# One core: finer waits before a head's scores, and another order of copies and coefficients at the end of the first norm

### What is the reference?

```python
def mlstm_chunkwise(q, k, v, i_pre, f_pre):        # 4 heads, chunks of 64
    def step(carry, inp):
        C, n, m = carry
        ...
        s = jnp.einsum('bhtd,bhsd->bhts', qb, kb) * w_intra
        num = (jnp.einsum('bhts,bhsv->bhtv', s, vb)
               + w_inter[..., None] * jnp.einsum('bhtd,bhdv->bhtv', qb, C))
        den = jnp.sum(s, -1) + w_inter * jnp.einsum('bhtd,bhd->bht', qb, n)
        h = num / jnp.maximum(jnp.abs(den), jnp.exp(-m_t))[..., None]
        ...
        C = decay[..., None, None] * C + jnp.einsum('bhsd,bhsv->bhdv', wk, vb)
...
# in token_mixer: h is scaled by the root mean square of its 256 values
    h = h * lax.rsqrt(jnp.mean(h * h, -1, keepdims=True) + RMS_EPS)

# the layer
        mix = token_mixer(x, ...)
        x = layer_norm(ALPHA * x + mix, ln1_g[l], ln1_b[l])
        ffn = moe(x, ...)          # 64 experts, 8 of each token; router scores = sigmoid(x @ w_router)
        ple = jax.nn.sigmoid(x @ w_pg[l] + b_pg[l]) * (p[l] @ w_p[l])
        x = layer_norm(ALPHA * x + ffn + ple, ln2_g[l], ln2_b[l])
```

### Which lines change?

Three edits: ScalarE makes the first three embedding copies one after the other ahead of the centring of tile 3; VectorE makes the fourth tile's coefficients ahead of tile 2's gain and offset; TensorE waits, before each write to a bank of a head's inputs, for the square of that bank alone.

```diff
@@ scalar engine, end of the first norm
                 if t:
                     centre(t - 1, rstd2, off2, 0)
-            embedding(0)
+            for n in range(3):
+                embedding(n)
             centre(3, rstd2, off2, 0)
-            embedding(1)
-            embedding(2)
             x1_high(0)
             x1_high(1)
             hi_split(1, R + 16, S)
@@ vector engine, projection "out"
                     chunk(0)
                     chunk(1)
+                    coefficients(3, mv2, rstd2, off2, 0)
                     gain_and_offset(2, x1_left)
-                    coefficients(3, mv2, rstd2, off2, 0)
                     gain_and_offset(3, x1_left)
@@ tensor engine, head_inputs(h)
                     pe.wait_ge(rsum_read, GG)
-                else:
-                    pe.wait_ge(num_read, NT * h)
+
+                def bank_read(t):
+                    if h:
+                        pe.wait_ge(num_read, NT * (h - 1) + t + 1)
+
+                bank_read(0)
                 for t in range(NT):
                     at = slice(t * P, (t + 1) * P)
                     ins = mm(aux[:, 0, at], kT[:, at], qT[:, at], start=True, stop=True)
                 ins.then_inc(a_done, 1)
+                bank_read(1)
                 mm(aux[:, 1, :], sel[:, h, :], u_row[:, :], start=True, stop=True).then_inc(a_done, 1)
+                bank_read(2)
                 mm(aux[:, 2, :], sel[:, h, :], win_row[:, :], start=True, stop=True).then_inc(a_done, 1)
+                bank_read(3)
                 for t in range(NT):
                     at = slice(t * P, (t + 1) * P)
                     ins = nc.tensor.transpose(aux[:, 3, at], kT[:, at], ident[:, :])
```

### Where does the old version spend its time?

The page is one execution under the profiler, slowest core; times in us unless marked ns, Lnnn a source line. Parts: engine busy times, 40 slices in busy tenths (PEclk is TensorE's granted clock), DMA queues, the critical chain, the costliest instruction groups (busy, mean ns, idle before and its releaser), DMA issues.

```text
span 1338.4 us, 17341 instructions
## 1 busy us (share of the span) xinstructions
PE 1283.0 (96%) x6101; PEld 1045.0 (78%) x6101; DVE 942.8 (70%) x1071; ACT 753.3 (56%) x720; POOL 329.7 (25%) x198
## 2 busy tenths in 40 slices
PE   7999999999999999897999999999999999999997
PEld 6887778777788888776778888888788888888774
DVE  5324453423335364689999999999999999999487
ACT  4321342532244332426888888888888888888421
POOL 2000002000000010533334434444344443443200
PEclk9999989899999999888999999999999999999999
DMA  7221211122232525246999999999999999999693
GB/s 253 95 95 63 94 63 63 63 63 66 94 124 95 184 76 181 92 187 244 370 365 374 361 373 357 368 368 360 378 363 361 362 359 378 376 369 354 231 391 128
DMA packets 82409, 319.18 MB, mean 238 GB/s; under 512 B 16232, under 2 KB 19904, under 8 KB 57408
## 3 DMA queue, kind: packets, MB, share of 16 engines
q1 hardware_dynamic: 59328, 275.82, 55.0%
q0 software_dynamic: 18784, 33.63, 6.8%
q10 hardware_dynamic: 4256, 9.21, 2.0%
HBM read 314.40 MB, written 38.80 MB: 264 GB/s over the span
## 4 chain that ended last, share of the span: by engine, by line
PE 72%; DMA 14%; DVE 7%; ACT 3%; issue 2%; POOL 1%; ACTq 0%; SPq 0%; POOLq 0%; DVEq 0%
PE ps L1652 18%; PE ps L1654 17%; PE ps L1653 17%; DMA dn<-in_w_down_e 5%; DMA xg<-x_rows,list_index 4%; PE aux L1652 4%; PE aux L1654 3%; PE aux L1653 3%; PE ps L1916 3%; DMA yt<-y_rows 2%; DVE gu_l L1506 2%; PE ps L2029 1%; DMA gu<-in_w_up_e 1%; ACT gu_h L996 1%; ACT dn_h L1005 1%
## 5 line engine op out<-in xcount | busy, mean ns | idle before, releaser
L1506 DVE TENSOR_TENSOR gu_l<-gu,gu_h 128x2048 fp32r<-128x2048 f32 x128 | 296.1, 2314 | 1.3 <-ACT gu_h L996 1.3
L996 ACT ACTIVATE gu_h<-gu 128x2048 fp32r<-128x2048 f32 x128 | 244.3, 1910 | 29.8 <-DMA gu<-in_w_up_e 14.7
L1091 DVE TENSOR_TENSOR w_l<-raw,w_h 128x2048 fp32r<-128x2048 f32 x41 | 94.0, 2292 | 189.4 <-ACT w_h L763 189.3
L1652 PE MATMUL ps<-gu_h,xgT_h 128*128 128x512 f32 x512 | 206.8, 404 | 9.4 <-DVE xgT_l L1469 7.2
L726 POOL DMA_INDIRECT y_rows<-y_sb,list_index x64 | 121.0, 1890 | 353.6 <-ACT y_sb L1011 353.6
L1654 PE MATMUL ps<-gu_h,xgT_l 128*128 128x512 f32 x512 | 201.0, 393 | 0.0
L1653 PE MATMUL ps<-gu_l,xgT_h 128*128 128x512 f32 x512 | 200.2, 391 | 0.0
L763 ACT ACTIVATE w_h<-raw 128x2048 fp32r<-128x2048 f32 x48 | 91.9, 1915 | 182.1 <-PE ps L1654 150.5
L1515 DVE TENSOR_TENSOR dn_l<-dn,dn_h 128x2048 fp32r<-128x2048 f32 x64 | 146.7, 2293 | 31.7 <-ACT dn_h L1005 31.3
L713 POOL DMA_INDIRECT xg<-x_rows,list_index x66 | 146.8, 2224 | 48.1 <-issue 26.6
L1005 ACT ACTIVATE dn_h<-dn 128x2048 fp32r<-128x2048 f32 x64 | 123.2, 1924 | 25.7 <-DMA dn<-in_w_down_e 25.5
(11 more groups left out here) (340 smaller groups left out, 2338.5 us busy)
## 6 DMA issues: line engine op xcount, KB each, us to landing
gu<-in_w_gate_e SPq DMA_DIRECT2D x64, 1024.0 KB, 7.8
gu<-in_w_up_e SPq DMA_DIRECT2D x64, 1024.0 KB, 11.3
dn<-in_w_down_e SPq DMA_DIRECT2D x64, 1024.0 KB, 11.6
raw<-in_w_in SPq DMA_DIRECT2D x28, 1024.0 KB, 5.0
yt<-y_rows SPq DMA_DIRECT2D x3, 4096.0 KB, 16.0
raw<-in_w_pa SPq DMA_DIRECT2D x4, 1024.0 KB, 5.0
raw<-in_w_pb SPq DMA_DIRECT2D x4, 1024.0 KB, 5.1
raw<-in_w_out SPq DMA_DIRECT2D x4, 1024.0 KB, 5.0
```

What stands on the lines that cost most here:

```text
L996: nc.scalar.activation(gu_h[s % 2][:, :, at, :], gu[s % 3][:, :, at, :], ACT.Copy).then_inc(gu_high, 1)
L1091: TT(w_l[s][:, :, :], raw[s][:, :, :], w_h[s][:, :, :].bitcast(F32), ALU.subtract).then_inc(lo_ready, 1)
L1506: TT(gu_l[s % 3][:, :, at, :], gu[s % 3][:, :, at, :], gu_h[s % 2][:, :, at, :].bitcast(F32), ALU.subtract).then_inc(gu_low, 1)
L1652: mm(bank, a_h, b_h, start=first, stop=False)
```

### What were the times without the change?

| what | value |
|---|---|
| time, median of 3 | 1342.77 us (1342.71 to 1346.21) |
| the profiled execution's own time | 1340.12 us |
| span of the profile | 1338.4 us |
| TensorE busy | 1283.0 us (96%) |
| VectorE, ScalarE, GpSimd busy | 942.8, 753.3, 329.7 us |
| the chain that ended last | PE 72%, DMA 14%, DVE 7%, ACT 3% |

### Did it help?

Run time went down by 0.86%.

| | before | after |
|---|---|---|
| time, median | 1342.74 us (1342.37 to 1346.21, 4 runs) | 1332.19 us (1329.70 to 1333.30, 4 runs) |
| the profiled execution's time, its span | 1340.12, 1338.4 us | 1333.30, 1331.6 us |
| TensorE busy | 1283.0 us | 1276.1 us |

The ratio is 0.9914, with a 95% interval of 0.9893 to 0.9935: faster by 0.86%, and 0.0086 x 1342.7 = 11.5 us against the 7.0 us forecast. That more was gained than the 7.0 us forecast is clear of the noise.

The account below looks back on a forecast made before the run. The prediction took TensorE (96% busy) to bound the kernel. Heads 3.7, norm's end 2.8 and clock 0.5 summed to 7.0 us, so 1342.8 - 7.0 = 1335.8 us, range 1332.0 to 1339.6.

Parts of the forecast that it names:

- The heads' wait: Before three heads' scores, TensorE idles until ScalarE squares the fourth bank; waiting per bank was to take off 3.7 us.
- the next weights' low halves hardly wait: At the heads: the next weights' low halves were to cause hardly any wait, the work behind moving with the scores.
- The clock: Matmuls lengthened from 0.40 to 0.63 us after the norm's end pause; some recovery there and behind heads' scores, 0.5 us.
- The norm's end: TensorE's 2.76 us wait for the second embedding copy goes; 2.8 us kept, with a new wait of some 1.4 behind.
- The way to no gain: Shifted work meets the low clock in denser stretches, each matmul costing 0.2 us more: 1345 us; chance of slower 0.03.

### Why the prediction fell short, point by point

*The heads' wait: right in the main.* The forecast took off 3.7 us, because TensorE no longer stands idle until the fourth bank is squared. From the start of a head's last matmul to the start of the next head's scores it was 1.82 us and is now 0.43 us, three times: 4.2 us. The transposes, the only work that needs the fourth bank, start without a wait. One clause missed: the forecast said that the next weights' low halves hardly wait. TensorE, being earlier, now waits for them 1.5, 1.6 and 1.0 us in the three traces without the pause, against 0.2, 1.4 and none in three with it, so about 0.8 us comes back.

*The clock: this step failed.* The forecast gave all effects of the clock 0.5 us, where the runs showed about 5.5. It read the low clock (matmuls of 0.63 instead of 0.40 us) at the norm's end; behind the heads' scores it named a possible gain but gave no row for it, although the kernel before shows it there: granted clock 0.70, 0.67 and 0.84 in the first microseconds from the scores of the three heads on, and the second broadcast of head 2 at 1.91 us instead of 1.02. The kernel after has 1.00 at each. The stretch from the first head's products to the norm's end took 380.0, 376.6 and 379.3 us in three traces with the pause and 369.0, 369.1 and 368.6 us in three without it or any filler, 9.7 us less in the mean. The pauses are 4.2 of it. The remaining 5.5 I put down to matmuls that ran at 1.2 GHz and now run at 2.4, less the 0.8 that came back. In these traces TensorE was busy in the stretch for 371.4 us in the mean with the pause and for 364.5 without it, at the same work. Of those 6.9 us 0.5 belong to the pause (4.2 from start to start, of which 3.7 idle), which leaves 6.4 for the clock. That is the main cause of the larger gain.

With the heads' waits changed alone the kernel took 1334.4 against 1343.5 us (medians), 10.1 us by the ratio; the whole change gave 11.5, and the intervals of the two overlap. The executions agree: the mean granted clock was 0.981 over 29 of the kernel before and 0.985 over 8 with the heads' waits changed alone. If all the work took twice as long at the low level, an estimate from clock times span, that is 6.8 us less lost to it, near the 6.4 that the traces give.

*That it is the idle time which brings the fall: likely, not shown.* In the traces a pause of 1.2 us before a head's scores was followed by a fall within some microseconds in 8 of 9 places. With the pause kept in length but filled with small matmuls, 0.33 us of it left idle, it was 1 of 6. With no idle time there, with or without fillers, it was 0 of 12. The Trainium skill, page "TensorE: Matmul & The Clock Gate", section "Part 1: The HAM clock gate", says that the gate goes by how busy the engine has lately been and that the place of a change differs between runs of one kernel. The traces agree that the same pause need not have the same outcome: in the 10 us from the scores of the third head (head 2) on, the unchanged kernel had 0.66 in one execution and 1.00 in another.

*What stays open.* Three kernels had small matmuls as fillers ahead of the heads' scores: the old wait filled, the same with the norm's end changed, and fillers without the old wait. In their traces the clock was 1.00 behind the scores in 8 of 9 places, and the stretch from the first head's products to the norm's end (372.8, 375.4 and 371.7 us) was on average 5.3 us shorter than with the idle pause. The times showed only 2.8, 2.3 and 2.4 us (the second against the norm's end changed alone, the others against the kernel before), and for none of the three is that clear of the noise. The part behind, from the norm's end to the first expert, took 77.6, 75.6 and 77.7 us in those traces and 73.8 to 76.7 in the six others, so some was given back there. The mean granted clocks of all executions fit the times better than the traces: by the same estimate (each against the kernel before in its own series) the fillers saved 3.9, 3.9 and 3.1 us of slow work, about half of the 6.8 that the heads' change saved. With 8 to 29 executions this is a hint and no proof that in other executions the clock was low in spite of the fillers; no trace shows where. That the narrow matmuls themselves bring part of it is not excluded. The clock's share of 5.5 us therefore rests on the traces with and without the pause and on the times and granted clocks with the heads' waits changed alone, not on the fillers.

*The norm's end: this term failed too, hidden by the other miss.* The forecast kept 2.8 us. The mechanism was there: the three copies of embedding products ran in a row, TensorE's 2.76 us wait for the second of them was gone, and a new wait for x1's low halves came in its place, 2.4 us instead of the 1.4 estimated. The router's logits were ready 11.6 us earlier than before, where the stage had begun 8.3 us earlier. But ScalarE's next step, the sigmoid of the logits, stands behind six DMAs that ScalarE issues (four of x1's rows, two of constants) and a table load, and began only 10.0 us earlier, and VectorE's choice of experts with it. Here is that queue in the kernel after (DMAs are ACTq; the logits are ready at 556.04, the table load for the sigmoid starts at 557.38):

```profile
550.56 4.13 ACTq L966 DMA_DIRECT2D x_rows<-xres  x4
555.02 0.99 ACTq L968 DMA_DIRECT2D bias_bc<-in_b_pg  x1
556.04 1.31 ACTq L969 DMA_DIRECT2D bias_bc<-in_ln_g  x1
557.38 1.28 ACT L971 ACT_TABLE_LOAD   x1 [6.61 <-issue]
```

TensorE then ran out of work and waited 2.9 us for the chosen experts, and its granted clock was 0.50 behind that wait, so that the first list of tokens was only 6.7 us earlier. Part of that is the first trace of before, which had no wait and no low clock there: from the counts of the chosen experts to the first list it took 8.4 us, in a second trace of the same kernel 10.0, and 11.7 in the kernel after. Against the second trace the new order gains about 1.9 us ahead of the counts and loses 1.7 behind them. With the norm's end changed alone the kernel took 1344.5 us, a ratio of 1.0018 (0.9996 to 1.0040): no gain. From x1's transposes to the first expert's transposes it took 75.7 us with the heads' waits changed alone, 75.4 with both changes and 75.6 in that second trace of before.

*The way to no gain: it did not come.* The forecast feared that the shifted work would meet the low clock in denser stretches. Behind the heads the opposite came. From x1's transposes to the first list of tokens the granted clock was 0.90 after the change and 0.86 in both traces of before: the low clock moved to other places, the one behind the wait for the chosen experts among them, and was no longer in all. It saved next to no time, since the waits grew: TensorE was busy 43.0 us and idle 6.7 in this stretch, against 44.0 and 5.9 in the second trace of before.

*The sum and the range.* With the terms that the runs showed, the heads' 3.7 becomes 4.2, the norm's end's 2.8 becomes nothing and the clock's 0.5 becomes 5.5 (6.4 less what came back): 9.7 us in place of 7.0. So one miss hid part of the other. The range allowed 10.8 us of gain at the most and was missed by 0.8 us; what the 11.5 measured have above 9.7 is within their interval (8.7 to 14.4).

### What carries over to other kernels?

Where TensorE is the limit, price a short pause not by its length alone: read the granted clock and the matmuls' durations in the stretch behind it, and compare them with the same operations elsewhere. Here 4.2 us of pauses stood for 9.7 in the traces. In a stage that alternates between engines, follow the earlier result through the queue of each engine that it passes, the DMAs that ScalarE issues among them, before counting it; what a removed wait gives may go into the next one. And compare kernels over many executions, with their granted clocks, before a difference of two traces is believed: the fillers looked twice as good in their traces as in their times.

### What did the runs show of the hardware?

A pause of 1.2 us between stretches in which TensorE was otherwise busy was enough to be followed by the 1.2 GHz level in 8 of 9 places (three heads in three traces). After a pause of 2.4 us at the norm's end the clock stayed at 1.00 in two traces and fell to 0.50 in two others, of programs that are alike there. Executions of the kernel before spread from 1339.4 to 1351.3 us in one series of 29, a standard deviation of 3.1 us, with mean granted clocks of 0.976 to 0.985. Those with the lower clock were on the whole the longer ones (correlation -0.6), so the clock is part of the spread, and a difference of 3 us can't be read from one trace of each kernel.
